# Decoder layer on eight cores: opening loads in parts, squares on VectorE, one rounding step moved

**Trace summary.** One profiled execution on the slowest core, in us unless ns is written; L12 is line 12 of the kernel. 1 busy time (PEld: TensorE's weight loads), 2 busy tenths in 40 slices (PEclk: granted clock), 3 DMA queues, 4 the chain that ended last, 5 costly groups with the idle time before them and its releaser, 6 DMA issues.

```text
span 508.8 us, 9290 instructions; the slowest of 8 cores (505.4 to 508.8 us)
## 1 busy us (share of the span) xinstructions
PE 499.3 (98%) x3992; PEld 475.9 (94%) x3992; DVE 191.4 (38%) x420; ACT 106.4 (21%) x159; POOL 72.8 (14%) x101
## 2 busy tenths in 40 slices
PE   6999899999999999999999999999999999999997
PEld 6999789999998888998889987999999999999997
DVE  2995325555873533423334252335121111110004
ACT  4834424312102112111110111300320000010012
POOL 3971001010100100100002400000411111111210
PEclk8999999999999999999999999999999999999999
DMA  7964502002034210311502999556999899998931
GB/s 209 321 212 135 169 2 81 3 5 80 0 100 114 84 41 36 131 43 43 206 1 76 269 336 362 184 195 192 279 331 325 293 291 298 288 294 290 301 133 44
DMA packets 26440, 86.48 MB, mean 170 GB/s; under 512 B 4480, under 2 KB 5644, under 8 KB 26400
## 3 DMA queue, kind: packets, MB, share of 16 engines
q1 hardware_dynamic: 25824, 83.78, 51.1%
q0 software_dynamic: 576, 2.11, 1.3%
HBM read 84.23 MB, written 1.65 MB: 169 GB/s over the span
## 4 chain that ended last, share of the span: by engine, by line
PE 95%; DMA 2%; DVE 1%; ACT 1%; issue 0%; SPq 0%; DVEq 0%; ACTq 0%
PE unit_bank L1235 41%; PE unit_bank L1279 27%; PE unit_bank L1248 6%; PE small_bank L1398 3%; PE unit_bank L1287 2%; PE logit_pair L1377 2%; PE logit_pair L1248 2%; DMA xraw<-in_xT 1%; PE turn_pair L1385 1%; PE logit_pair L1367 1%; PE logit_pair L1378 1%; PE small_bank L1408 1%; DMA raw<-in_w_fg 1%; PE turn_pair L1434 1%; PE turn_pair L1248 1%; PE logit_pair L1235 1%
## 5 line engine op out<-in xcount | busy, mean ns | idle before, releaser
L1279 PE MATMUL unit_bank<-wh,xh 128*128 128x256 f32 (+1 forms) x384 | 110.4, 288 | 0.0
L1279 PE MATMUL unit_bank<-wh,xl 128*128 128x256 f32 (+1 forms) x384 | 108.3, 282 | 0.0
L1279 PE MATMUL unit_bank<-wl,xh 128*128 128x256 f32 (+1 forms) x384 | 108.3, 282 | 0.0
L1235 PE MATMUL unit_bank<-x5g,raw 128*128 128x132 f32 x832 | 94.1, 276 | 0.0
L1235 PEld LDWEIGHTS unit_bank<-x5g,raw 128*128 128x128 f32 x832 | 93.8, 190 | 0.0
L1279 PEld LDWEIGHTS unit_bank<-wh,xh 128*128 128x128 f32 x384 | 72.4, 189 | 0.1
L1279 PEld LDWEIGHTS unit_bank<-wl,xh 128*128 128x128 f32 x384 | 72.3, 188 | 0.0
L1279 PEld LDWEIGHTS unit_bank<-wh,xl 128*128 128x128 f32 x384 | 72.2, 188 | 0.0
L1235 PEld LDWEIGHTS unit_bank<-xg,raw 128*128 128x128 f32 x320 | 37.8, 190 | 4.9 <-issue 2.9
L1235 PE MATMUL unit_bank<-xg,raw 128*128 128x132 f32 x320 | 41.4, 282 | 0.1
L1235 PE MATMUL unit_bank<-hid,raw 128*128 128x132 f32 x352 | 39.8, 276 | 0.0
(11 more groups left out here) (309 smaller groups left out, 675.7 us busy)
## 6 DMA issues: line engine op xcount, KB each, us to landing
raw<-in_stream SPq DMA_DIRECT2D x126, 512.0 KB, 5.4
xraw<-in_xT SPq DMA_DIRECT2D x8, 514.0 KB, 11.8
oraw<-in_stream SPq DMA_DIRECT2D x8, 512.0 KB, 7.4
nF<-scratch_fb SPq DMA_DIRECT2D x8, 512.0 KB, 3.8
raw<-in_w_fg SPq DMA_DIRECT2D x2, 544.0 KB, 6.7
mB<-scratch_mrows SPq DMA_DIRECT2D x1, 792.0 KB, 6.1
xg<-in_x_own SPq DMA_DIRECT2D x1, 528.0 KB, 3.4
xres<-in_x_own SPq DMA_DIRECT2D x1, 528.0 KB, 16.1
```

The lines of the kernel that those rows point to most:

```text
L1235: ins = nc.tensor.matmul(bank(n)[:, 0:TO], whole(p)[:, first:first + P], x[:, k], start=k == 0, stop=k == len(tiles) - 1)
L1279: ins = nc.tensor.matmul(bank(n)[:, 0:w], s, m[:, cols], start=k == 0 and j == 0, stop=k == KC - 1 and j == 2)
```

**Old kernel.**

| what | before |
|---|---|
| time, median of 3 runs | 513.81 us (511.73 to 526.35) |
| the profiled execution: its time, its span | 510.65 us, 508.8 us |
| TensorE busy | 499.3 us (98%) |
| VectorE, ScalarE, GpSimd busy | 191.4 us (38%), 106.4 us (21%), 72.8 us (14%) |
| chain that ended last | TensorE 95%, DMA 2%, VectorE 1%, ScalarE 1% |

**Task.**

```python
def rmsnorm(x, g):
    y = x * lax.rsqrt(jnp.mean(x * x, axis=-1, keepdims=True) + EPS)
    return y * g

def project_in(x, g_mix, w_in, ...):
    z = rmsnorm(x, g_mix) @ w_in            # (tokens, 1024) @ (1024, 5648)
    mq, mk, mv, mo, mi, mf, fq, fk, fv, ff, ga, gb = split(z)
    fq = rmsnorm(fq.reshape(bn, t, H_F, DH_F), g_qn)   # norm over each head of 64
    fk = rmsnorm(fk.reshape(bn, t, H_F, DH_F), g_kn)
    ...
# then: mLSTM chunk recurrence, forgetting attention (prompt and paged decode),
# gated merge, SwiGLU FFN, gated per-layer input embedding
```

**Patch.** The first weight piece is loaded as columns 0:256, then x tile 0, then columns 256:1024. ScalarE rounds the 256 columns and the first 344 columns of x tile 0 by themselves, and TensorE starts on region 0 with those. The load of the second key piece is issued ahead of x tile 4 as before. All squares are summed by VectorE into one accumulator; GpSimd's `xg` scaling goes to ScalarE, behind the square of each tile. The rounding of value piece (`fv`, 0, 1) moves from a place ahead of the first head norm to one behind it.

```diff
@@ _steps
+                if PIECES[p] == ("fv", 0, 1):
+                    at[p] = UNIT["fk", 2, 1]
...
     for k in range(KC):
+        steps += [("first", 0)] if k == 0 else []
+        steps.append(("x", k))
         steps += [("split", FK[0])] if k == 0 else []
-        steps.append(("x", k))
         steps += [("split", FK[1])] if k == 3 else []
@@ sync
+            def first_loads():
+                sp.dma_start(raw[0][:, 0:256], a["stream"][FK[0]][:, 0:256]).then_inc(first_w, 16)
+                sp.dma_start(xraw[:, 0, :], a["xT"][0]).then_inc(x_in[0], 16)
+                sp.dma_start(raw[0][:, 256:D], a["stream"][FK[0]][:, 256:D]).then_inc(w_in[0], 16)
...
-                    if i in (0, 4):
-                        load(FK[i // 4])
-                    sp.dma_start(xraw[:, i, :], a["xT"][i]).then_inc(x_in[i], 16)
+                    if i == 0:
+                        first_loads()
+                    else:
+                        sp.dma_start(xraw[:, i, :], a["xT"][i]).then_inc(x_in[i], 16)
+                    if i == 3:
+                        load(FK[1])
@@ gpsimd
-                if kind == "x":
-                    if i == 0:
-                        pool.wait_ge(gain_in, 16)
-                    pool.wait_ge(x_in[i], 16)
-                    nc.gpsimd.tensor_scalar(xg[:, i], xraw[:, i, PW:], gcol[:, i:i + 1], None, ALU.mult).then_inc(xg_done, 1)
-                if kind == "x" and i % 2 == 0:
...
-                        nc.gpsimd.tensor_tensor(acc[:], acc[:], sq[:, 0], ALU.add).then_inc(sq_sum, 1)
@@ scalar
+                if kind == "first":
+                    act.wait_ge(first_w, 16)
+                    nc.scalar.copy(wh[0][:, 0:256], raw[0][:, 0:256]).then_inc(first_hi, 1)
+                elif kind == "x":
...
+                    if i == 0:
+                        nc.scalar.activation(xh[:, 0, reg(0)], xraw[:, 0, reg(0)], ACT.Identity, scale=gcol[:, 0:1]).then_inc(first_x, 1)
+                        nc.scalar.activation(xh[:, 0, 344:], xraw[:, 0, 344:], ACT.Identity, scale=gcol[:, 0:1]).then_inc(x_hi, 1)
+                    else:
+                        nc.scalar.activation(xh[:, i], xraw[:, i], ACT.Identity, scale=gcol[:, i:i + 1]).then_inc(x_hi, 1)
                     if i >= 2:
-                        if i % 2 == 0:
-                            act.wait_ge(sq_sum, i // 2)
-                        else:
-                            act.wait_ge(sq_odd, i // 2)
+                        act.wait_ge(sq_sum, i - 1)
                     nc.scalar.activation(sq[:, i % 2], xraw[:, i], ACT.Square).then_inc(sq_done, 1)
+                    nc.scalar.activation(xg[:, i], xraw[:, i, PW:], ACT.Identity, scale=gcol[:, i:i + 1]).then_inc(xg_done, 1)
@@ vector
-                if k % 2 == 1:
...
+                if k:
+                    squares(k - 1)
+            def squares(k):
+                dve.wait_ge(sq_done, k + 1)
+                if k == 0:
+                    nc.vector.tensor_copy(sq_acc[:], sq[:, 0]).then_inc(sq_sum, 1)
+                else:
+                    dve.wait_ge(sq_sum, k)
+                    nc.vector.tensor_tensor(sq_acc[:], sq_acc[:], sq[:, k % 2], ALU.add).then_inc(sq_sum, 1)
...
+                if kind == "first":
+                    dve.wait_ge(first_hi, 1)
+                    nc.vector.tensor_tensor(wl[0][:, 0:256], raw[0][:, 0:256], wh[0][:, 0:256].bitcast(F32), ALU.subtract).then_inc(first_lo, 1)
@@ tensor
+                if k == 0:
+                    pe.wait_ge(first_lo, 1)
+                    pe.wait_ge(first_x, 1)
+                    for n in (0, 3):
+                        window_part(n, k, (0, 1))
+                    pe.wait_ge(x_hi, 1)
+                    for n in (1, 2, 4, 5):
+                        window_part(n, k, (0, 1))
```

More of the change, by code:

```diff
@@ L378, in program @@
         k_end = top[0]
-        acc_odd = at("acc_odd", k_base, [P, TW])
+        sq_acc = at("sq_acc", k_base, [P, TW])
         xg = at("xg", k_end - KC * TO * 4, [P, KC, TO])
@@ L432, in program @@
         sq = take("sq", [P, 2, TW])
-        acc = take("acc", [P, TW])
         assert top[0] <= f_end
@@ L469, in program @@
         gain_in, small_in = sem("gain_in"), sem("small_in")
+        first_w, first_hi, first_lo, first_x = (sem(n) for n in ("first_w", "first_hi", "first_lo", "first_x"))
         x_in = [sem(f"x_in{k}") for k in range(KC)]
@@ L476, in program @@
         own2_in, xg2_done = sem("own2_in"), sem("xg2_done")
-        x_hi, x_lo, sq_done, sq_sum, sq_odd, sq_all = (sem(n) for n in ("x_hi", "x_lo", "sq_done", "sq_sum", "sq_odd", "sq_all"))
+        x_hi, x_lo, sq_done, sq_sum = (sem(n) for n in ("x_hi", "x_lo", "sq_done", "sq_sum"))
         gturn_mm = sem("gturn_mm")
@@ L691, in _ @@
             for kind, i in STEPS:
-                if kind == "x":
-                    if i == 0:
-                        pool.wait_ge(gain_in, 16)
-                    pool.wait_ge(x_in[i], 16)
-                    nc.gpsimd.tensor_scalar(xg[:, i], xraw[:, i, PW:], gcol[:, i:i + 1], None, ALU.mult).then_inc(xg_done, 1)
-                if kind == "x" and i % 2 == 0:
-                    pool.wait_ge(sq_done, i + 1)
-                    if i == 0:
-                        nc.gpsimd.tensor_copy(acc[:], sq[:, 0]).then_inc(sq_sum, 1)
-                    else:
-                        pool.wait_ge(sq_sum, i // 2)
-                        nc.gpsimd.tensor_tensor(acc[:], acc[:], sq[:, 0], ALU.add).then_inc(sq_sum, 1)
-                elif kind == "split":
+                if kind == "split":
                     split(i)
@@ L755, in split @@
                 w = width(p)
-                nc.scalar.copy(wh[ORDER[p] % NW][:, 0:w], raw[slot(p)][:, 0:w]).then_inc(w_hi, 1)
+                lo = 256 if p == FK[0] else 0
+                nc.scalar.copy(wh[ORDER[p] % NW][:, lo:w], raw[slot(p)][:, lo:w]).then_inc(w_hi, 1)
             def rsqrt(n, *parts):
@@ L770, in _ @@
             for kind, i in STEPS:
-                if kind == "x":
+                if kind == "first":
+                    act.wait_ge(first_w, 16)
+                    nc.scalar.copy(wh[0][:, 0:256], raw[0][:, 0:256]).then_inc(first_hi, 1)
+                elif kind == "x":
                     act.wait_ge(gain_in, 16)
                     act.wait_ge(x_in[i], 16)
-                    nc.scalar.activation(xh[:, i], xraw[:, i], ACT.Identity, scale=gcol[:, i:i + 1]).then_inc(x_hi, 1)
+                    if i == 0:
[3 more added lines that the diff above has]
+                        nc.scalar.activation(xh[:, i], xraw[:, i], ACT.Identity, scale=gcol[:, i:i + 1]).then_inc(x_hi, 1)
                     if i >= 2:
-                        if i % 2 == 0:
-                            act.wait_ge(sq_sum, i // 2)
-                        else:
-                            act.wait_ge(sq_odd, i // 2)
+                        act.wait_ge(sq_sum, i - 1)
                     nc.scalar.activation(sq[:, i % 2], xraw[:, i], ACT.Square).then_inc(sq_done, 1)
+                    nc.scalar.activation(xg[:, i], xraw[:, i, PW:], ACT.Identity, scale=gcol[:, i:i + 1]).then_inc(xg_done, 1)
                 elif kind == "split":
@@ L783, in _ @@
                 elif kind == "normx":
-                    act.wait_ge(sq_all, 1)
-                    nc.scalar.copy(sum_hi[:], acc_odd[:]).then_inc(sum_hi_done, 1)
+                    act.wait_ge(sq_sum, KC)
+                    nc.scalar.copy(sum_hi[:], sq_acc[:]).then_inc(sum_hi_done, 1)
                     act.wait_ge(normx_mm, 1)
@@ L1072, in _ @@
                         dve.wait_ge(w_hi, ORDER[i] + 1)
-                        w = width(i)
-                        nc.vector.tensor_tensor(wl[ORDER[i] % NW][:, 0:w], raw[slot(i)][:, 0:w], wh[ORDER[i] % NW][:, 0:w].bitcast(F32), ALU.subtract).then_inc(lo_dve, 1)
+                        lo, w = (256 if i == FK[0] else 0), width(i)
+                        nc.vector.tensor_tensor(wl[ORDER[i] % NW][:, lo:w], raw[slot(i)][:, lo:w], wh[ORDER[i] % NW][:, lo:w].bitcast(F32), ALU.subtract).then_inc(lo_dve, 1)
                 elif kind == "unit":
@@ L1077, in _ @@
                 elif kind == "normx":
+                    squares(KC - 1)
                     dve.wait_ge(sum_hi_done, 1)
-                    nc.vector.tensor_tensor(sum_lo[:], acc_odd[:], sum_hi[:].bitcast(F32), ALU.subtract).then_inc(sum_lo_done, 1)
+                    nc.vector.tensor_tensor(sum_lo[:], sq_acc[:], sum_hi[:].bitcast(F32), ALU.subtract).then_inc(sum_lo_done, 1)
                     decode_columns()
@@ L1244, in window_part @@
                 lo, hi = REGIONS[r]
-                h, l = (b[:, k % 4 * 256 + c % 2 * P:k % 4 * 256 + c % 2 * P + P] for b in piece(pieces[k // 4]))
+                h, l = (b[:, k % 4 * 256 + c % 2 * P:k % 4 * 256 + c % 2 * P + P] for b in ((wh[0], wl[0]) if n < PARTS and k == 0 else piece(pieces[k // 4])))
                 for j in passes:
@@ L1252, in arrived @@
             def arrived(k):
-                pe.wait_ge(x_hi, k + 1)
```

(8 more changed lines are left out.)

**Forecast.** TensorE, busy 98% of the span, was taken to bound the kernel. 2.0 (first matmul) + 0.5 (clock) + 1.7 (head norm) = 4.2 us off about 511.7 gave 507.5 us, range 505.0 to 511.0.

**After the run.** The edit saved 0.55% of the run time.

| what | before | after |
|---|---|---|
| time, median of 20 runs each | 512.79 us (510.08 to 552.0) | 509.24 us (507.14 to 588.87) |
| ratio after / before | | 0.9945, 95% interval 0.9923 to 0.9967 |
| the profiled execution: its time, its span | 510.65, 508.8 us | 508.84, 506.7 us |
| spans of the eight cores, mean | 507.0 us | 504.7 us |
| TensorE busy | 499.3 us (98%) | 499.9 us (99%) |

The kernel is 0.3 to 0.8% faster.

What follows compares the result with a forecast made beforehand.

Steps and rivals of the forecast that it cites:

- undisturbed 511.7: Whole kernel before: the time in us, an undisturbed level, from which the forecast took off its 4.2 us.
- Head norm, 1.7 us: First head norm: TensorE's wait for the keys' square, behind the late value piece's rounding, should go entirely, 1.7 us.
- First matmul 2.0 us earlier: Opening: the first matmul should start near 8.6 instead of 10.60 us, by earlier landing and shorter scaling of tile 0.
- The earlier landing: Opening, x tile 0: 384 KB less ahead of it, at about 300 GB/s, saves 1.2 us.
- The scaling of 344 columns: Opening, x tile 0: scaling only 344 of 1028 columns before the first matmul saves another 0.8 us.
- tile 1 should also come about 2 us earlier: Opening, second x tile: needs ScalarE's rounding of the remaining 768 weight columns, yet should come about 2 us earlier.
- Clock, 0.5 us: Opening, after the first wait: a shorter gap may avoid part of TensorE's half clock; 0.5 of at most 1.4 us.
- GpSimd's sums, off the path: Opening: GpSimd's sums disappear; being off the path, they add no term to the gain.
- ScalarE keeps up with 2.8 us a tile: From tile 2 on: TensorE needs 2.8 us a tile, ScalarE 2.4, so ScalarE keeps up, narrowly.

Runs made afterwards that it cites:

- second comparison: The changed kernel as it is, run again against the kernel before on another chip than four others: ratio 0.9912 (0.9875 to 0.9948), mean time 509.0 us.
- first comparison: The changed kernel against the kernel before, 20 runs each: median 509.24 against 512.79 us, ratio 0.9945 (0.9923 to 0.9967).

**Why the prediction was right in direction and where its terms missed.**

The forecast was 507.5 us, 4.2 us less than an undisturbed 511.7, made of 1.7 us at the first head norm, 2.0 us from an earlier first matmul and 0.5 us of clock. Measured were 509.24 us and a ratio of 0.9945 (0.9923 to 0.9967), about 2.8 us, and in a second comparison 0.9912 (0.9875 to 0.9948), about 4.5 us.

The sum came this near in part by luck: about 1 us that the forecast gained at the start was lost at the second tile, and GpSimd's relief, which it put at nothing, gave back 0.8 us.

**Main cause.** The change shortens waits of TensorE in the first 57 us of a kernel in which it is otherwise busy 98% of the time, and most of that reaches the end. With the rounding moved alone the mean core went from 508.4 to 506.8 us and the time to 0.9949 (0.9916 to 0.9982) of before. With it, taking the sums and the own columns from GpSimd brought the mean core to 506.1 us, and the loads in parts to 505.1 us. Which part is the largest depends on the order: taken first the rounding gave 1.5 us a core, taken last 0.8 us, the loads in parts taken last 1.0 us. A little is lost again near 272 us, where TensorE waits for own columns that are loaded and scaled anew: 0.2 to 0.7 us on three of eight cores, before 0.2 us on one.

**Head norm, 1.7 us: right in mechanism, its size that of one core.** The forecast said that the keys' square only stood behind the rounding of a late value piece. With the rounding moved alone the wait was gone on all eight cores. In the trace before it had been 1.7 us on the slowest core and 0.3 to 1.8 us, in the mean 0.9, over all. Moving the rounding alone was worth 1.5 us a core; why more than the wait is open. With it put back alone in the changed kernel the wait returned, 1.0 to 1.4 us on five cores and 0.8 in the mean, and cost 0.8 us a core.

**First matmul 2.0 us earlier: most of it came, and more than half of that was lost one tile later.** From one slowest core to the other it moved from 10.60 to 7.81 us, over eight cores from 9.63 to 7.95 us in the mean. The earlier landing gave 1.15 us, as forecast (1.2). The scaling of 344 columns gave less than the 0.8 us forecast: it took 0.58 us against 1.15 for the whole tile. The step that failed is "tile 1 should also come about 2 us earlier". All bytes that lay ahead of tile 1 still do, so TensorE, early with tile 0, met a new wait of 0.5 to 2.0 us (mean 1.0). With tile 1's work fed from tile 0's data, so that it need not land, that wait was 0.5 us on seven cores, which is ScalarE's: square, own columns and the rest of the rounding stand ahead of the scaling of tile 1. So about half of the new wait was the landing and half ScalarE's order.

**Clock, 0.5 us: under-sized for the kernel, and missed on the slowest core.** Before, 74% of the cores ran at half the clock for a while in the opening, with all of the change but the loads in parts 62%, with the whole change 8 to 11%. In the kernel before this cost little: from the first matmul to the own columns such cores took 23.9 to 24.2 us, the others, which waited 0.6 us for GpSimd instead, 23.7 to 23.9. With GpSimd relieved and the loads whole it was 23.9 to 24.2 against 22.6 to 22.7 us, so the clock came to be worth 1.3 us or more only by a part of the change that the forecast took for idle. Over the whole kernel such cores took 2.3 us more there (506.92 against 504.62), a part of which is that their loads came later. 2.3 us times the drop from 62 to 8% is 1.2 us, and the cores that kept the clock were 0.2 us longer in the whole change (504.86): by this estimate fewer losses of the clock are all of the 1.0 us that the loads in parts gave the mean core.

But the time is that of the slowest of eight. Of 18 runs of the first comparison the six in which no core lost the clock took 507.1 to 507.8 us, as forecast; the other twelve, where such a core was always the slowest, took 508.5 to 512.5. In the second comparison it was three runs of 507.3 to 508.6 and three of 508.5 to 511.5. In the trace such a core waited 2.0 us for tile 1, ran it at 1.2 GHz, and began tile 2 at 17.62 us, hardly earlier than the slowest core before (17.74).

**"GpSimd's sums, off the path": wrong in effect.** GpSimd also scaled the own columns, between the sums. On five of eight cores of the kernel before, the five that kept the clock, TensorE waited 0.6 us for them:

```profile
PE unit_bank L1235 <- POOL xg L696: 0.6, 1, 0.6
```

The slowest core's row of waits, which the forecast was made from, has no such line. Beside a sum of GpSimd's VectorE's remainder of a tile took 3.25 us, and 1.29 us in the kernel without these sums. The Trainium skill, SBUF — State Buffer, section "Who interferes with whom", says that a VectorE instruction with two inputs in SBUF contends with a GpSimd instruction that reads SBUF; the 3.25 and 1.29 us agree with that.

**ScalarE keeps up with 2.8 us a tile: right.** Behind tile 1 TensorE has no listed wait for x tiles on the slowest core; a wait of 0.2 us for the second weight piece's remainder shows on two cores.

**What to carry to other kernels.**

An earlier first load buys only what the second load allows: write down the bytes ahead of each tile, not of the first alone. An instruction that waits for a load belongs behind those of the same engine that need nothing of it: here a square stood behind such a rounding, and TensorE waited up to 1.8 us for it. Where the time is the slowest core's, look at the waits and the granted clock of all cores before sizing a term: one core's rows hide what another waits for, and a wait that hides behind another is worth nothing until that one is gone.

**What was not expected of the hardware.**

Equal waits did not have equal effects on the clock. In the kernel before cores 1, 2 and 5 each waited 3.1 us for x tile 0; core 1 then ran at half the clock for a while, cores 2 and 5 did not. Their windows from 8 to 20 us (busy time, matmuls, granted clock), in that order:

```profile
8.00:20.00 12.00, 9.40 (x52) 0.86 0.97 304
8.00:20.00 12.00, 10.15 (x65) 1.00 0.97 307
8.00:20.00 12.00, 10.33 (x66) 1.00 0.97 302
```

What decides it no run here shows. And a short ScalarE instruction costs more than its columns: in the changed kernel the scaling of 132 columns took 0.39 us and of 344 columns 0.58, that of 1028 columns 1.15 us. They overlap a little: from one start to the next it was 0.29 us for the 132 columns, 0.49 for the 344 and 0.96 for a square of 1028, so 132 columns, an eighth of a tile, held the engine for nearly a third of a tile's time.
